# Four of the eight whole expert columns gathered late, among the v rows, in a decoder layer on eight cores

## The diff under test

The whole columns are now 0 to 3, gathered first, and 28 to 31, each put in behind five v columns. A u column and a v column are fetched for 4 to 27. The first 16 gathers wait until those under way, with a u column counted as 1 and a whole one as 2, are at most 8; from then on the bound is 19 gathers, as before. The late whole columns go into the homes of columns 0 to 3, once TensorE has used these, and TensorE takes them just ahead of the last four v columns. The experts of a group are picked by three wide instructions (compare, multiply, reduce) in place of one for each expert; the groups of picks are 0, 1-3, 4-7, 8-15, 16-23, 24-27, 28-31. Of the dots only that of column 0 stands ahead of the second choice.

```diff
--- before.py
+++ after.py
@@ -89,11 +89,18 @@
 
 SPANS = [(j, j + GROUP) for j in range(0, COLS - GROUP, GROUP)] + [(j, j + 2) for j in range(COLS - GROUP, COLS, 2)]
 SPAN_OF = {j: m for m, (first, last) in enumerate(SPANS) for j in range(first, last)}
-MERGED = 8
-GATHERS = [("uv", j) for j in range(MERGED)]
-GATHERS += [(table, j) for table in ("u", "v") for j in range(MERGED, COLS)]
-
-PICKED = [0, 1, 2] + list(range(GROUP, COLS + 1, GROUP))
+FIRST_WHOLE, LAST_WHOLE = range(4), range(COLS - 4, COLS)
+WHOLE = [*FIRST_WHOLE, *LAST_WHOLE]
+SPLIT_COLS = range(len(FIRST_WHOLE), COLS - len(LAST_WHOLE))
+GATHERS = [("uv", j) for j in FIRST_WHOLE] + [("u", j) for j in SPLIT_COLS]
+for _i, _j in enumerate(SPLIT_COLS):
+    GATHERS.append(("v", _j))
+    if _i % 5 == 4 and _i < 20:
+        GATHERS.append(("uv", LAST_WHOLE[_i // 5]))
+
+USED_IN = [*range(SPLIT_COLS[-GROUP]), *LAST_WHOLE, *SPLIT_COLS[-GROUP:]]
+
+PICKED = [0, 1, 4, 8, 16, 24, 28, 32]
 
 EXPERTS = NKEY * NKEY
 ABSENT = 4.0 * EXPERTS
@@ -101,22 +108,32 @@
 FIRST_SLOTS = 4
 GSLOTS = FIRST_SLOTS + WSLOTS
 
+BURDEN, UNDER_WAY = {"uv": 2, "u": 1}, 8
 DONE_SEMS = 19
+SECOND = GATHERS.index(("u", TOPK))
+
+
+def must_have_landed(n):
+
+    first = max(n - DONE_SEMS + 1, 0)
+    while n < SECOND and sum(BURDEN[table] for table, _ in GATHERS[first:n + 1]) > UNDER_WAY:
+        first += 1
+    return first - 1
 
 
 
 SPARE = 9
-U_HOMES = list(range(MERGED)) + list(range(GSLOTS, GSLOTS + SPARE)) + list(range(MERGED, GSLOTS))
+U_HOMES = list(range(FIRST_SLOTS)) + list(range(GSLOTS, GSLOTS + SPARE)) + list(range(FIRST_SLOTS, GSLOTS))
 
 
 
 V_HOMES = GSLOTS * [None] + [GSLOTS - 1 + k for k in range(len(U_HOMES) - GSLOTS + 1)]
-V_HOMES += list(range(COLS - len(V_HOMES)))
+V_HOMES += [FIRST_SLOTS + k for k in range(SPLIT_COLS[-1] + 1 - len(V_HOMES))]
 
 
 def last_dot(h):
 
-    return max(range(h, COLS, len(U_HOMES)))
+    return max(range(h, SPLIT_COLS[-1] + 1, len(U_HOMES)))
 
 
 AHEAD = 4
@@ -290,6 +307,10 @@
         unsplit = [spare_room[:, i * D:(i + 1) * D] for i in range(2 * HI_SLOTS)]
         u_homes = [place[:, 0:D] for place in gathered] + unsplit + [mem_rows[:, 0, :], gained_four, h_four]
         v_homes = [gathered[j][:, D:2 * D] if h is None else u_homes[U_HOMES[h]] for j, h in enumerate(V_HOMES)]
+
+        def v_row_of(j):
+            return gathered[LAST_WHOLE.index(j)][:, D:2 * D] if j in LAST_WHOLE else v_homes[j]
+
         x_rep = bank(5, 2)
         EXPERT_BANK = 7
 
@@ -365,7 +386,7 @@
 
         def landed(engine, table, j):
 
-            round_, left = divmod(GATHERS.index((table if j >= MERGED else "uv", j)), DONE_SEMS)
+            round_, left = divmod(GATHERS.index(("uv" if j in WHOLE else table, j)), DONE_SEMS)
             engine.wait_ge(gather_done[left], 16 * (round_ + 1))
 
         def pair_sums(engine, dst, src, pairs, at_):
@@ -459,6 +480,10 @@
             for n, (table, j) in enumerate(GATHERS):
                 if table in ("u", "uv"):
                     home, before = U_HOMES[j % len(U_HOMES)], j - len(U_HOMES)
+                    if j in LAST_WHOLE:
+                        home = LAST_WHOLE.index(j)
+                        before = last_dot(home)
+                        pool.wait_ge(v_used, home + 1)
                     if j in PICKED:
                         pool.wait_ge(experts_ready, PICKED.index(j) + 1)
                     if home == GSLOTS + SPARE - 2:
@@ -473,8 +498,8 @@
                         pool.wait_ge(dots_done, last_dot(V_HOMES[j]) + 1)
                 if (table != "v" and before < 0 or table == "v" and V_HOMES[j] is None) and FIRST_SLOTS <= home < GSLOTS:
                     pool.wait_ge(w_used, NW - WSLOTS + home - FIRST_SLOTS + 1)
-                if n >= DONE_SEMS:
-                    landed(pool, *GATHERS[n - DONE_SEMS])
+                if must_have_landed(n) >= 0:
+                    landed(pool, *GATHERS[must_have_landed(n)])
                 picked = expert_i[:, j // TOPK, j % TOPK:j % TOPK + 1].bitcast(U32)
                 if table == "uv":
                     pool.indirect_dma_start(
@@ -488,7 +513,7 @@
                     ).then_inc(gather_done[n % DONE_SEMS], 16)
                 else:
 
-                    pool.wait_ge(v_picked, SPAN_OF[j] - SPAN_OF[MERGED] + 1)
+                    pool.wait_ge(v_picked, SPAN_OF[j] - SPAN_OF[SPLIT_COLS[0]] + 1)
                     pool.indirect_dma_start(
                         out=v_homes[j], out_offset=None, in_=halves,
                         in_offset=bass.IndirectOffsetOnAxis(ap=weighed_i[:, j:j + 1].bitcast(U32), axis=0),
@@ -828,14 +853,14 @@
             peer_scores(1)
 
 
-            for j in range(COLS):
+            for j in USED_IN:
                 pe.wait_ge(spread_ready, SPAN_OF[j] + 1)
                 landed(pe, "v", j)
                 for q in range(QUADS):
-                    if j == COLS - 1 and q == QUADS // 2:
+                    if j == USED_IN[-1] and q == QUADS // 2:
                         ins.then_inc(v_used, 1)
                     ins = pe.matmul(ps[q * OWN:(q + 1) * OWN, EXPERT_BANK, 0:FQ], spread[:, j, :],
-                                    v_homes[j][:, q * FQ:(q + 1) * FQ], start=(j == 0), stop=(j == COLS - 1))
+                                    v_row_of(j)[:, q * FQ:(q + 1) * FQ], start=(j == 0), stop=(j == USED_IN[-1]))
                 ins.then_inc(v_used, 1)
 
         @block.scalar
@@ -1423,12 +1448,13 @@
                     if first == 0 or (half, eight) != (first // TOPK, first % TOPK // 8):
                         continue
                     group = slice(first % TOPK, first % TOPK + last - first)
-                    for k in range(group.start, group.stop):
-                        step.on(dve.scalar_tensor_tensor(match[:, k, 0:n], iota_cand[:, 0:n], best_at[:, half, k:k + 1],
-                                                         cand_id[:, half, 0:n], ALU.is_equal, ALU.mult,
-                                                         accum_out=expert[:, half, k:k + 1]))
-                    settle()
-                    if first < MERGED:
+                    these = match[:, group, 0:n]
+                    shape = [P, last - first, n]
+                    chain(dve.tensor_tensor(these, iota_cand[:, 0:n].unsqueeze(1).broadcast_to(shape),
+                                            best_at[:, half, group].unsqueeze(2).broadcast_to(shape), ALU.is_equal))
+                    chain(dve.tensor_tensor(these, these, cand_id[:, half, 0:n].unsqueeze(1).broadcast_to(shape), ALU.mult))
+                    chain(dve.tensor_reduce(expert[:, half, group], these, AX, ALU.add))
+                    if first in WHOLE:
                         dve.tensor_copy(expert_i[:, half, group], expert[:, half, group]).then_inc(experts_ready, 1)
                         continue
 
@@ -1478,7 +1504,7 @@
             def dot(j):
 
                 landed(dve, "u", j)
-                row = u_homes[U_HOMES[j % len(U_HOMES)]]
+                row = u_homes[LAST_WHOLE.index(j) if j in LAST_WHOLE else U_HOMES[j % len(U_HOMES)]]
                 dve.scalar_tensor_tensor(row, row, 1.0, x_rep, ALU.mult, ALU.mult,
                                          accum_out=dots[:, j:j + 1]).then_inc(dots_done, 1)
 
@@ -1494,7 +1520,7 @@
                 at_ = slice(*SPANS[m])
                 n = at_.stop - at_.start
                 dve.wait_ge(gelu_done, m + 1)
-                if at_.start >= MERGED:
+                if at_.start in SPLIT_COLS:
 
                     chain(dve.tensor_scalar(absent[:, at_], acts[:, at_], 0.0, ABSENT, ALU.is_equal, ALU.mult))
                     dve.tensor_tensor(weighed_i[:, at_], absent[:, at_], v_row.rearrange("p h k -> p (h k)")[:, at_],
@@ -1513,14 +1539,16 @@
             dve.wait_ge(rep_turned, 1)
             dve.wait_ge(groups_ready, 1)
             dot(0)
-            dot(1)
             choose(1)
-            dot_group(0, skipped=2)
+            dot_group(0, skipped=1)
             finish_gates(0)
             finish_gates(1)
-            for m in range(1, len(SPANS)):
+            for m in range(1, SPAN_OF[LAST_WHOLE[0]]):
                 dot_group(m, m - 1)
-            weigh_group(len(SPANS) - 1)
+            weigh_group(SPAN_OF[LAST_WHOLE[0]] - 1)
+            for m in range(SPAN_OF[LAST_WHOLE[0]], len(SPANS)):
+                dot_group(m)
+                weigh_group(m)
 
             dve.wait_ge(quartered, QUADS)
             early, late = slice(0, 2 * OWN), slice(2 * OWN, 4 * OWN)
```

## The program it belongs to

```python
def peer_ffn(x_n, w_q, sub_keys, u, v):     # 256 tokens, D = 1024, 8 heads, 128**2 experts
    q = (xc @ w_q).reshape(128, 8, 2, 128)
    sc = jnp.einsum('thpc,hpnc->thpn', q, sub_keys)
    top_s, top_i = lax.top_k(sc, 16)
    cand_s = top_s[:, :, 0, :, None] + top_s[:, :, 1, None, :]
    cand_i = top_i[:, :, 0, :, None] * 128 + top_i[:, :, 1, None, :]
    ...
    best_s, best_pos = lax.top_k(cand_s, 16)
    experts = jnp.take_along_axis(cand_i, best_pos, axis=-1)
    g = jax.nn.softmax(best_s, axis=-1)
    ue = jnp.take(u, experts, axis=0)
    ve = jnp.take(v, experts, axis=0)
    act = jax.nn.gelu(jnp.einsum('td,thkd->thk', xc, ue), approximate=False)
    y = jnp.einsum('thk,thkd->td', g * act, ve)
```

## Where the time went without the edit

| | us |
|---|---|
| time, median of 3 runs | 216.6 (216.45 to 217.2) |
| the profiled execution's own time | 218.19 |
| its span, slowest of 8 cores | 216.3 |
| spans of the other seven cores | 213.1 to 215.5 |
| busy: PE / VectorE / ScalarE / GpSimd | 135.2 / 126.9 / 66.2 / 60.7 |
| chain that ended last: share of DMA | 52% |
| all DMA traffic | 66.08 MB, 305 GB/s over the span |

### Profiler output for the unedited kernel

How to read it: one execution, slowest core, us unless ns; L and a number is a source line. 1 busy time by engine, 2 the same in 40 slices (tenths; PEclk the granted TensorE clock), 3 DMA queues, 4 the chain that set the end, 5 groups by cost and what they waited for, 6 DMA issues and landing times.

```text
span 216.3 us, 3931 instructions; the slowest of 8 cores (213.1 to 216.3 us)
## 1 busy us (share of the span) xinstructions
PE 135.2 (63%) x1504; PEld 96.4 (45%) x1504; DVE 126.9 (59%) x444; ACT 66.2 (31%) x165; POOL 60.7 (28%) x77
## 2 busy tenths in 40 slices
PE   5799989999999998788584081006600000178672
PEld 4699969888868785685362040002200000022120
DVE  0199886748884534621229748999978798610001
ACT  2673288766863652311314222030000000000000
POOL 5000007000000000000007785856646566571000
PEclk9999999999999999999999755555575555555998
DMA  5999999999999999999999999999999999999721
GB/s 138 257 321 330 323 332 327 336 332 332 320 332 339 323 338 318 314 355 327 338 321 327 314 327 335 333 317 304 302 311 305 321 344 333 327 309 320 297 109 30
DMA packets 13874, 66.08 MB, mean 305 GB/s; under 512 B 2739, under 2 KB 2995, under 8 KB 8736
## 3 DMA queue, kind: packets, MB, share of 16 engines
q1 hardware_dynamic: 5696, 37.00, 52.4%
q0 software_dynamic: 8064, 28.77, 40.9%
q10 hardware_dynamic: 96, 0.07, 0.1%
HBM read 70.48 MB, written 0.13 MB: 326 GB/s over the span
## 4 chain that ended last, share of the span: by engine, by line
DMA 52%; PE 19%; DVE 7%; POOL 6%; issue 6%; ACT 5%; SPq 2%; DVEq 0%; POOLq 0%; ACTq 0%
DMA spare_room<-uv_rows,weighed_i 21%; DMA room<-weights 18%; DMA room<-uv_rows,expert_i 13%; PE ps L510 8%; PE ps L522 3%; POOL spare_room L485 3%; ACT w_hi L904 3%; POOL room L480 2%; PE ps L601 2%; PE ps L535 1%; PE ps L583 1%; SPq L401 1%; PE ps L624 1%; PE ps L668 1%; ACT room L883 1%
## 5 line engine op out<-in xcount | busy, mean ns | idle before, releaser
L837 PE MATMUL ps<-room,k_memt 128*32 128x256 f32 x192 | 18.7, 509 | 55.1 <-DMA room<-uv_rows,weighed_i 36.8
L837 PEld LDWEIGHTS ps<-room,k_memt 128*32 128x32 f32 x192 | 6.0, 132 | 67.7 <-DVE k_memt L1504 52.6
L480 POOL DMA_INDIRECT room<-uv_rows,expert_i x8 | 7.7, 966 | 78.1 <-DVE expert_i L1450 75.6
L1482 DVE SCALAR_TENSOR_TENSOR room<-room,ps 128x1024 f32<-128x1024 f32 x20 | 24.1, 1218 | 5.3 <-DMA room<-uv_rows,expert_i 5.0
L601 PE MATMUL ps<-room,turned 128*32 128x256 f32 x192 | 13.3, 423 | 10.6 <-DMA room<-weights 10.4
L492 POOL DMA_INDIRECT room<-uv_rows,weighed_i x16 | 15.8, 990 | 10.2 <-DMA spare_room<-uv_rows,expert_i 2.9
L1151 DVE TENSOR_TENSOR ring_lo<-room,w_hi 128x2048 fp32r<-128x2048 f32 x6 | 13.7, 2289 | 4.6 <-ACT w_hi L904 4.5
L1099 ACT ACTIVATE acts<-dots,root_of 128x4 f32<-128x4 f32 (+1 forms) x9 | 2.7, 299 | 42.6 <-DVE room L1482 23.9
L522 PE MATMUL ps<-stage,x_room 128*128 128x256 f32 x64 | 14.2, 381 | 0.0
L1528 DVE TENSOR_TENSOR mem_rows<-mem_rows,ps 64x256 f32<-64x256 f32 x1 | 0.4, 414 | 23.1 <-PE ps L837 23.1
L601 PEld LDWEIGHTS ps<-room,turned 128*32 128x32 f32 x192 | 6.6, 119 | 15.6 <-issue 12.7
(11 more groups left out here) (247 smaller groups left out, 296.5 us busy)
## 6 DMA issues: line engine op xcount, KB each, us to landing
room<-weights SPq DMA_DIRECT2D x31, 1024.0 KB, 18.8
room<-weights SPq DMA_DIRECT2D x2, 512.0 KB, 10.0
mem_rows<-mem SPq DMA_DIRECT2D x1, 1024.0 KB, 25.8
stage<-keys SPq DMA_DIRECT2D x1, 1024.0 KB, 11.1
x_room<-first_x SPq DMA_DIRECT2D x1, 608.0 KB, 6.0
x_room<-late_x SPq DMA_DIRECT2D x1, 512.0 KB, 7.5
room<-uv_rows,expert_i POOLq DMA_INDIRECT x20, 29.4
room<-uv_rows,weighed_i POOLq DMA_INDIRECT x16, 24.3
```

What stands on the lines that cost most here:

```text
L480: pool.indirect_dma_start(out=gathered[home], out_offset=None, in_=uv_rows, in_offset=bass.IndirectOffsetOnAxis(ap=picked, axis=0),).then_ ...
L837: ins = pe.matmul(ps[q * OWN:(q + 1) * OWN, EXPERT_BANK, 0:FQ], spread[:, j, :], v_homes[j][:, q * FQ:(q + 1) * FQ], start=(j == 0), stop= ...
L1482: dve.scalar_tensor_tensor(row, row, 1.0, x_rep, ALU.mult, ALU.mult, accum_out=dots[:, j:j + 1]).then_inc(dots_done, 1)
```

## Expected

Transfers, not an engine, were taken to bound the kernel from about 114 us: 216.6 - 0.5 (start of gathers) - 0.4 (tail) = 215.7 us, between 213.4 and 218.2; faster 0.43, within 0.3% 0.26, slower 0.31.

## On the chip

The kernel now needs 2.4% more time.

The kernel after takes 222.79 us in the median of four runs (221.94 to 224.23), beside 216.9 us for the kernel before: slower by about 5.9 us; the ratio is 1.0244, interval 1.0177 to 1.0311. In some executions of any of these kernels one die of the chip is at a lower granted clock and the time is some per cent longer; ratios with their intervals, and in the sections on the experiments and behind them the medians too, leave such executions out (the ratio of this kernel rests on 221.94 and 222.69 us).

The account below looks back on a forecast made before the run.

Parts of the forecast that it names:

- the stretch is bound by transfers: From about 114 us to the end transfers, not an engine, bound the kernel; DMA share 0.98 at 115 us, 1.00 at 190 to 200.
- the two waits that the prediction took for those of the last gathers: Waits of 27.5 and 17.9 us for landing in the chain of waits, read as gathers issued into an already deep queue.
- The sum: Whole kernel: 216.6 us less 0.5 at the start of the gathers and 0.4 in the tail, giving 215.7 us.
- The strongest way to the slower side: At the end, work after the last whole column outlasts the last v rows, with a shorter queue: 218.0 us; slower overall 0.31.
- The work behind the last landing: After the last whole column lands: dot 1.22 us, gelu and weighing about 1.1, six columns of matmuls about 0.46 each; some 5.1.
- eight units under way do not let the queue run dry: During the gathers, eight units, 4 MB or about 13 us, should keep the queue filled against 316 to 336 GB/s draining.
- the wide picks and the single dot are worth nothing at the end: Second choice starts 1.22 us sooner, wide picks cost VectorE about the same; neither on the path while the queue is full.
- the tail's loss of transfer is uneven load: Over the tail's 8 us some 5.5 us of transfer is lost to uneven load among DMA engines; 0.4 us to be won.

## Afterwards

### Why the kernel became slower, and where the prediction failed

The main cause: GpSimd issues all gathers in one order, and the first late whole column stands in it behind the fifth v column while its home is free only once VectorE has taken dot 21, that of u column 21. GpSimd stood there for 4.3 to 12.1 us on the eight cores, with v gathers behind it of which the first were ready. On the two cores where it stood longest the DMA share fell (to 0.73 and 0.75 over 10 us), every later v row came later, and one of them was the slowest of all, at 220.6 us. With the four late columns moved back in GpSimd's order (the first behind v column 13, the last where it stood) and nothing else changed, the ratio to the kernel before went from 1.0244 (1.0177 to 1.0311) to 1.0069 (1.0031 to 1.0108). On the chip of this second figure, with the first left behind the fifth v column and the other three moved forward, it was 1.026 (1.0147 to 1.0373). With the limit of eight units under way taken away the stall was 11.0 us on every core, the share fell to 0.13 on core 5, and the kernel took 225.11 us; moving the late columns back in that kernel gave 218.96.

The stall is not a loss by its length alone. On core 3 of the kernel after it took 10.04 us and the share stayed at 0.97 or more. GpSimd of the kernel before stands for 9.0 to 9.9 us at about 142 us on cores 0 to 3, for the experts of the second half, and the share stays at 0.98 or more there.

Beside it there is a second path of nearly the same length. On core 5, where the stall was 6.51 us, the share stayed at 0.97 or more up to 200 us and the last rows landed at 210.30 us, 2 us earlier than in the kernel before; the core ended at 220.2 us because 6.8 us of work stood behind the last landing, 0.7 us before. In the execution of 221.94 us it was the slowest core.

One die of the chip (cores 0 to 3 in the kernels before and after) has pauses of VectorE and TensorE that the other has not; it is the stalling die below.

Step by step:

- That the stretch is bound by transfers was right: the share is 0.96 or more in every stretch of 10 us from 120 to 200 us on every core of the kernel after, but for the two named. (Of the two waits that the prediction took for those of the last gathers, the one of 27.5 us began at 137 us, among the u gathers; the share bears the reading without it.) What was drawn from it was not. The sum took it that a queue so deep hides whatever GpSimd and VectorE do, and it never followed a late whole column to what it waits for. The diff has that wait in plain sight, `last_dot(home)` and the home of column 0, and with 21 homes for u it is dot 21; v column 8 can go once dot 12 and a weighing are done, and from there nine dots of 1.22 us, or 11 us, are to come before dot 21 is taken. The pauses of VectorE add to it: the stall was 8.4 to 12.1 us on the stalling die and 4.3 to 6.5 us on the other. This is the step that failed, and it turned a forecast of -0.9 us into +5.9.
- The strongest way to the slower side was named in part: a last whole column near the end, with a shorter queue ahead of the v rows, at 218.0 us. Its direction was right, its size short by 4.8 us. The work behind the last landing was put at 5.1 us and took 6.8 us to the end of the matmuls on core 5, 4.74 us of it for 48 matmuls, put at 2.8 us (the estimate had six records to a column, the chain has eight, and the granted clock was 0.59 there, not 1.00). With the late columns moved back the same 48 took 2.87 us on core 0, at a granted clock of 1.00. By the Trainium skill, "TensorE: Matmul & The Clock Gate", section "What's actually happening", the array has two states, 1.2 GHz when idle or cold and 2.4 GHz when busy. The trace agrees: the granted clock is 0.50 while TensorE waits for rows, and 1.00 from 212 to 216 us, where core 1 has had no pause since 208. This tail ended core 5, but taking it away was not enough: with the stall kept and the last whole column moved forward, the other die's longest core came to 214.9 and 215.2 us (on another chip), the stalling die's stayed at 219.3 to 220.3, and the kernel took 222.5 us. With the stall shortened, moving it forward left 218.2 us beside 218.1, which is no difference.
- That eight units under way do not let the queue run dry was right for the stretch it spoke of (share 0.99 to 1.02 at 115 us, 0.96 to 1.01 up to 150), and the conclusion that the limit costs nothing was wrong: alone in the kernel before it took it to 220.0 us, beside 216.28 (two executions, 219.02 and 221.0). GpSimd needs 1.21 to 1.26 us for each of 56 gathers, some 70 of the 82 us between its first and its last on the slowest core before; with the limit it waits 5.49 us ahead of the fifth gather on core 3 and has no slack left for a later wait of 6.88 us for a weighing, so that the last gather goes out at 203.0 us on that core, on one chip, beside 199.6 for the kernel before on another. In the order of after the limit was not seen to add to the loss; without it the kernel took 225.11 us, on another chip, beside 222.3 for the kernel after (the middle of 221.94 and 222.69).
- That the wide picks and the single dot are worth nothing at the end was right: alone they gave 216.5 beside 216.28 us, a ratio of 1.0 (0.9955 to 1.0045). Eight experts take three instructions of 0.6 us, 1.8 us together, where the narrow ones were eight of 0.25 us:

```profile
117.35 0.61 DVE L1453 TENSOR_TENSOR junk<-const,stage 128x432 f32<-128x432 f32 x1
117.99 0.61 DVE L1455 TENSOR_TENSOR junk<-junk,stage 128x432 f32<-128x432 f32 x1
118.63 0.60 DVE L1456 TENSOR_REDUCE stage<-junk 128x8 f32<-128x432 f32 x1
```

- That the tail's loss of transfer is uneven load and would give back 0.4 us was not borne out: no kernel here with late whole columns was faster than the one before. Whether the tail's loss is uneven load no run tested.

What stays open is about 1%: with the late columns moved back the kernel is at 1.0069 to 1.011, with or without the limit. The candidates are the work behind the last landings (48 matmuls, a dot, a gelu and a weighing with the last whole column left near the end, 11 or 12 columns of matmuls with it moved forward), the wait of 4.5 to 7.3 us that is left on one die, and the matmuls that pile up on the stalling die; none was isolated, nor was the interplay of the limit and VectorE's stalls. For the first speaks the other die: with the late columns moved back GpSimd has no wait over 0.31 us there behind 150 us, and its longest core still takes 215.6 us beside 213.3.

### What to carry to other kernels

When an item moves in the order of an in-order issuer, write down for it every wait that it takes along and the time at which each ends, because everything behind it waits as well; a queue that is full on average does not hide a wait of 11 us where it happens to be shallow. The Trainium skill has the ground of it in "DMA: Bandwidth & Descriptors", section "Anatomy of one DMA — SWDGE (gpsimd) path": DMA engines do not wait on semaphores, the issuing sequencer does; here the 11.29 us for which GpSimd of the slowest core stood were such a wait, and transfers that could have run were not in the queue. Ask also whether an issuer that is nearly busy, as here at 1.21 to 1.26 us for each gather, can make up for a wait that is put in early.

### What the runs showed of the hardware

- One die of a chip, and not the other, has engines that stand still in the full stretch of DMA for no reason that the profile shows: TensorE took single matmuls of 0.58 us with pauses of 0.9 to 3.0 us, and VectorE stood for 1.7 to 3.9 us between two small instructions of a weighing. Which die it is differed from chip to chip. On the cores of the other die such pauses of TensorE were under 0.4 us. On the stalling die the matmuls pile up (102 and 135 of 256 on cores 1 and 3 of the kernel before, 152 to 167 on all four cores of the kernel after) and run off at about 0.07 us each as the transfers end, in 7.6 to 12.2 us. On the slowest core this run starts 3.55 us later than before and takes 3.35 us longer, together 6.9 of the 7.0 us by which the core ends later.
- Without the limit, the same stall of 11.02 us on GpSimd went by without loss on one die (its share stayed at 1.00 or more on core 0, and the cores ended at 211.0 to 214.3 us), and on the other the share fell to 0.13 (core 5; the cores ended at 221.6 to 223.3, where the kernel before ends at 208.4 to 217.1). There GpSimd had already stood once for 8.7 to 11.2 us, up to some 25 us before this stall began; the first die has no such stand.
